# A two-block transformer in float32 on one core: order of small loads at the start, and places of interruptions in matmul units

## What was changed

The condition that lets a hook run in a merged unit becomes "in the upper pass" for every tile; before, hooks of tiles 0 and 1 ran in the first pass of the half and those of tiles 2 and 3 in its second. Hooks of the cross attention, of the by-tile MLP and of the `fq` unit get other places. ScalarE makes the row sums (squares) of x and the pads ahead of the copy of the bias row. GpSimd waits for the last of the first weight chunks, loads cols, lam and mem, and then waits for the bias row and stores it. ScalarE waits for that store before it writes `pool_t`, which shares memory with the row.

```diff
@@ unit_m
-                        if part is parts[j // 2] and (b, j) in hooks:
+                        if part is upper and (b, j) in hooks:
@@ cross
-            unit_m(u + 1, XT, (2, 3, 0, 1), hooks={(0, 2): both(scores, 0, 1), (1, 1): both(turns, 0, 1),
+            unit_m(u + 1, XT, (2, 3, 0, 1), hooks={(0, 3): both(scores, 0, 1), (1, 0): both(turns, 0, 1),
                                                    (1, 3): both(values, 0, 1)})
@@ mlp
-                    transposes_late = {**second, (1, 1): lambda: hidden_turned(0)}
+                    transposes_late = {**second, (1, 1, 2) if m == 2 else (1, 1): lambda: hidden_turned(0)}
                     unit_x(u, XT, (0, 1), n, transposes_late)
-                    unit_m(u + 1, XT, (2, 3, 6, 7), hooks={(0, 1): lambda: hidden_turned(1)})
+                    unit_m(u + 1, XT, (2, 3, 6, 7), hooks={(0, 2): lambda: hidden_turned(1)})
@@ tensor program
-        unit_x(UNIT["fq"], XT, (2, 3), hooks={(1, 0): forget_turned, (1, 1): forget_sums})
+        unit_x(UNIT["fq"], XT, (2, 3), hooks={(1, 0, 1): forget_turned, (1, 1): forget_sums})
@@ scalar program
-        act.wait_ge(*fill("bias_row"))
-        act.activation(bias_row[0:4, :], bank("bias_row")[0:4, 0:384], ACT.Copy).then_inc(*free("bias_row"))
         act.dma_start(gain, d["gains"][1:2, :].to_broadcast((P, D))).then_inc(loaded["gain_mem"], 16)
...
             act.activation(pad[:, 64:], ident[:, 0:120], ACT.Copy).then_inc(pad_set, 1)
+        act.wait_ge(*fill("bias_row"))
+        act.activation(bias_row[0:4, :], bank("bias_row")[0:4, 0:384], ACT.Copy).then_inc(*free("bias_row"))
...
         stream(UNIT["l0_k"])
+        act.wait_ge(bias_stored, 16)
@@ gpsimd program
-        gp.wait_ge(*read("bias_row"))
-        gp.dma_start(row_dram, bias_row[0:4, :]).then_inc(bias_stored, 16)
+        gp.wait_ge(chunk_landed[HC - 1], 16)
         gp.dma_start(cols[:, :], d["cols"]).then_inc(loaded["consts"], 16)
         gp.dma_start(lam_in, d["lam"].to_broadcast((P, 4, 64))).then_inc(loaded["lam"], 16)
         for t in range(T):
             gp.dma_start(mem_rows[:, t, :], d["mem"][t * P:(t + 1) * P, :]).then_inc(loaded["mem"], 16)
+        gp.wait_ge(*read("bias_row"))
+        gp.dma_start(row_dram, bias_row[0:4, :]).then_inc(bias_stored, 16)
```

## The program it belongs to

```python
mem_n = rms_norm(mem, mem_norm_g)
for l in range(2):
    hn = rms_norm(h, norm_mix_g[l])
    h = h + (even_mixer(hn, ...) if l == 0 else odd_mixer(hn, ...))
    h = h + cross_attention(rms_norm(h, norm_xattn_g[l]), mem_n, wq, wkv, wo)
    h = h + sq_relu_mlp(rms_norm(h, norm_mlp_g[l]), w1, w2)      # (relu(h @ w1))**2 @ w2
x = rms_norm(h, final_norm_g)
# second block: adaLN modulation, forgetting attention + retention, MLP of 4096
h = _rms(x) * (1 + scale_m) + shift_m
...
x = x + gate_f * (square(relu(h @ w_mlp_in)) @ w_mlp_out)

# in even_mixer: q, k, v, u = split(h @ w_in); bias by distance from rel_bias; 
lam = exp(sum(lq1 * lk1)) - exp(sum(lq2 * lk2)) + lambda_init
o = diff_attention(q1, q2, k1, k2, v, lam, bias_dist)
```

## The kernel as it stood

| | |
|---|---|
| median of 3 runs | 1090.54 us (1088.89 to 1091.45) |
| the profiled execution's own time | 1090.96 us |
| its span in the profile | 1089.1 us |
| TensorE (PE) busy | 1077.3 us, 99% |
| VectorE (DVE) busy | 729.4 us, 67% |
| ScalarE (ACT) busy | 521.9 us, 48% |
| GpSimd (POOL) busy | 63.8 us, 6% |
| DMA over the span | 225.16 MB, mean 207 GB/s |
| chain that ended last | PE 95%, DVE 2%, ACT 1%, DMA 1% |

### One profiled run, no edit

The page is one execution under the profiler, slowest core; times in us unless marked ns, Lnnn a source line. Parts: engine busy times, 40 slices in busy tenths (PEclk is TensorE's granted clock), DMA queues, the critical chain, the costliest instruction groups (busy, mean ns, idle before and its releaser), DMA issues.

```text
span 1089.1 us, 14074 instructions
## 1 busy us (share of the span) xinstructions
PE 1077.3 (99%) x5867; PEld 931.6 (86%) x5867; DVE 729.4 (67%) x789; ACT 521.9 (48%) x598; POOL 63.8 (6%) x111
## 2 busy tenths in 40 slices
PE   9899999999999999999999999999999999999998
PEld 8888898898888888998887888888788887888886
DVE  4767565477878676766646777869767488574654
ACT  5555555354534445344545353544565465453441
POOL 1201000000000000000001000000201010000000
PEclk9999999999999999999999999999999999999999
DMA  9934563466786746554545778674334473655531
GB/s 367 343 142 174 193 213 116 174 213 251 269 331 219 297 158 220 189 192 162 205 150 207 275 261 333 215 301 182 120 144 165 152 253 119 227 194 193 193 116 39
DMA packets 33071, 225.16 MB, mean 207 GB/s; under 512 B 4288, under 2 KB 4484, under 8 KB 8560
## 3 DMA queue, kind: packets, MB, share of 16 engines
q1 hardware_dynamic: 26784, 187.97, 47.0%
q0 software_dynamic: 5824, 35.64, 9.1%
q10 hardware_dynamic: 400, 0.64, 0.2%
HBM read 223.16 MB, written 1.87 MB: 207 GB/s over the span
## 4 chain that ended last, share of the span: by engine, by line
PE 95%; DVE 2%; ACT 1%; DMA 1%; issue 0%; POOL 0%; ACTq 0%; DVEq 0%
PE ps L544 48%; PE ps L509 19%; PE ps L496 10%; PE ps L516 10%; PE ps L820 1%; PE ps L841 1%; PE ps L676 1%; PE ps L605 1%; DMA work<-in_lam 1%; DVE lo L1699 1%; PE ps L984 0%; PE ps L1030 0%; PE ps L686 0%; PE ps L615 0%; ACT hi L1176 0%
## 5 line engine op out<-in xcount | busy, mean ns | idle before, releaser
L1699 DVE TENSOR_TENSOR lo<-raw,hi 128x2048 fp32r<-128x2048 f32 x158 | 360.9, 2288 | 154.7 <-ACT hi L1176 154.5
L1176 ACT ACTIVATE hi<-raw 128x2048 fp32r<-128x2048 f32 x158 | 302.1, 1914 | 249.0 <-PE ps L544 142.0
L544 PE MATMUL ps<-hi,yt_hi 128*128 128x512 f32 x544 | 213.4, 392 | 0.0
L509 PE MATMUL ps<-xt,hi 128*128 128x512 f32 x896 | 212.4, 391 | 0.0
L544 PE MATMUL ps<-hi,yt_lo 128*128 128x512 f32 x544 | 211.7, 389 | 0.0
L544 PE MATMUL ps<-lo,yt_hi 128*128 128x512 f32 x544 | 211.7, 389 | 0.0
L509 PEld LDWEIGHTS ps<-xt,hi 128*128 128x128 f32 x896 | 166.1, 188 | 33.1
L544 PEld LDWEIGHTS ps<-hi,yt_lo 128*128 128x128 f32 x544 | 102.1, 188 | 21.2
L544 PEld LDWEIGHTS ps<-lo,yt_hi 128*128 128x128 f32 x544 | 102.2, 188 | 20.9
L544 PEld LDWEIGHTS ps<-hi,yt_hi 128*128 128x128 f32 x544 | 102.2, 188 | 20.9
L544 PE MATMUL ps<-hi,xt 128*128 128x512 f32 x352 | 117.6, 400 | 0.1
(11 more groups left out here) (280 smaller groups left out, 1099.8 us busy)
## 6 DMA issues: line engine op xcount, KB each, us to landing
raw<-in_weights SPq DMA_DIRECT2D x174, 1024.0 KB, 4.9
work<-in_w_ada POOLq DMA_DIRECT2D x16, 1536.0 KB, 7.7
work<-in_gains POOLq DMA_DIRECT2D x6, 512.0 KB, 4.1
work<-mod_rows POOLq DMA_DIRECT2D x6, 512.0 KB, 5.5
raw<-in_weights SPq DMA_DIRECT2D x4, 512.0 KB, 7.5
h<-in_x SPq DMA_DIRECT2D x2, 512.0 KB, 4.3
work<-in_pool SPq DMA_DIRECT2D x1, 1024.0 KB, 9.8
work<-in_mem POOLq DMA_DIRECT2D x2, 512.0 KB, 10.7
```

The lines of the kernel that those rows point to most:

```text
L509: mm = pe.matmul(ps[:, banks[j], :], hi[:, POS[(u, b)] % RING, k, j * P:(j + 1) * P], flat(x[2][:, b * HC + k]), start=(b == 0 and k == 0) ...
L544: mm = pe.matmul(ps[:, n, :], xs[:, c, t * P:(t + 1) * P], ws[:, slot, k, :], start=(first and k == 0 and i == 0), stop=(last and k == HC ...
L1176: act.activation(hi[:, p % RING], raw[:, p % RING], ACT.Copy).then_inc(hi_ready, 1)
L1699: dve.tensor_tensor(lo[:, p % RING], raw[:, p % RING], hi[:, p % RING].bitcast(F32), ALU.subtract)\
```

## Forecast, written ahead of the run

TensorE, busy 99% of the span, was taken as the bound; only its waits could go: 2.8 + 1.0 + 1.8 + 0.2 = 5.8 us, of which 5.4 kept: 1090.54 - 5.4 = 1085.1 us, within 1083.0 to 1088.0.

## On the chip

The edit saved 0.76% of the run time.

The changed kernel takes 1082.12 us (median of 4 runs, 1081.90 to 1082.39) against 1090.59 us (4 runs, 1088.89 to 1091.45): 8.5 us less, a ratio of 0.9924 with a 95% interval of 0.9907 to 0.9942.

The account below looks back on a forecast made before the run.

Parts of the forecast that it names:

- The late load: At the start: lambda load issued some 10 us earlier, so VectorE's refill comes before TensorE asks and its 2.8 us wait goes.
- The price of that wait: At the start, TensorE's wait for VectorE's subtraction: counted as gone whole, 2.8 us.
- The interruptions: At hooks: transposes come later, so TensorE's waits vanish; 1.0 us, up to 1.8 us and 0.2 us.
- 1.0 us in the cross attentions: Cross attention: scores about 1.9 us earlier, probability transposes about 1.4 us later; two waits of 0.5 us vanish.
- 1.8 us at the hidden rows: Hidden rows' transposes come 0.9 to 1.4 us later against waits of at most 0.8 us: up to 1.8 us gained.
- 0.2 us at the forget rows: The forget transposes: 0.2 us gained.
- The cut for what might go wrong: Of the summed 5.8 us, 5.4 kept: a hidden wait may stay in part or a short one open behind a moved hook.
- The fear of contention: At the start, 1 MB of mem delays a needed weight half by over 2.8 us; about 1093 us, chance of slower 0.03.

## Review

### Why the prediction was right about the waits, and what it missed behind and beside them

**The main cause.** The kernel became 8.5 us faster, 1090.59 to 1082.12 us, because TensorE, which bounds it, no longer stands still: once for 3.1 us at the start, with a stretch at half clock behind it that costs 1.5 us more, and eight times, counted by the waits of its weight loads, at interruptions, for 4.8 us in all. An interruption is a piece of other work, mostly transposes of what VectorE has just made, that TensorE does in the middle of a product with weights; in the wrong place it has to stand until VectorE is done. Each half was run by itself: the new order at the start alone took 4.7 us off (1091.14 to 1086.47 us), the new places of the interruptions alone 4.6 us (to 1086.54 us). The two add up to 9.3 us and not to 8.5 because the kernel before had a median of 1091.14 us beside them and of 1090.59 us beside the whole change; in the traces the spans are 4.3, 4.2 and 8.6 us shorter.

**The late load: right.** The forecast said that GpSimd held the lambda vectors' load behind the bias row, that VectorE and ScalarE stood behind it in order, and that TensorE stood 2.8 us for a subtraction. After, the load goes out at 12.60 instead of 23.36 us, the subtraction is done at 26.9 us, and the wait is gone. GpSimd's order alone took 4.1 us off, so ScalarE's order of row sums and copy is not what did it.

**The price of that wait: wrong, one of the two steps that failed.** The forecast took "the whole 2.8 us as gone" and nothing else; it had no term, and no rival, for the clock behind the wait. The granted clock in the stretch behind the wait, 36 to 39 us, was 0.51, so TensorE went on at 1.2 GHz and did 16 matmuls where it does 28 at 2.4 GHz. Matmul for matmul that cost 1.49 us, and the wait from start to start 3.09 us: the term was 4.58 us, not 2.8. That the clock fell because TensorE stood idle is shown: with 11 products of zeros put into the idle stretch the clock stayed at 1.00 and the kernel was 1.8 us faster, though it did more. That agrees with the Trainium skill, "TensorE: Matmul & The Clock Gate", section "What's actually happening", which says that an idle TensorE falls to 1.2 GHz and has to be busy again before it gets 2.4 GHz. The chain that ended last already had the sign in the kernel before: 24 matmuls in 4.63 us behind the wait, 0.19 us each, where 72 further on took 8.63 us, 0.12 us each (start us, us, what):

```profile
35.79 4.63 PE ps L496 x24
...
40.86 8.63 PE ps L496 x72
```

**The interruptions: right in kind, wrong in size, 3.0 us for 4.8 us.** This is the other step that failed, and it is short by as much, 1.8 us. The forecast said that the transposes, done later, find VectorE ready and that the waits vanish; after, none of these waits is left, and no new one opened. The size came from the waits of PE, 1.0 us in the cross attentions, 1.8 us at the hidden rows, 0.2 us at the forget rows. Laid side by side the traces give 2.03, 2.45 and 0.29 us. The PE rows count from the modelled end of the last matmul, which is drawn 0.39 us long where the next one could start 0.23 us behind it, so each wait loses some 0.16 us in them and the shortest are not there at all. The weight loads' waits at the same places were 2.1, 3.1 and 0.6 us, more than the gain at each. With the places of the cross attentions alone the kernel took 1.7 us less, and each of the two gained 1.0 us in the trace. The hidden rows and the forget rows were not run alone; their shares stand on the traces.

**The cut for what might go wrong: wrong.** The forecast took 0.4 us off its sum of 5.8 us for a wait that might stay. None stayed.

**The fear of contention: did not come.** The forecast's way to a slower kernel was that the 1 MB of mem, loaded among the first weights, delays a half that TensorE needs. The halves do come later: two that land at 23.0 and 31.0 us before land at 27.7 and 33.5 us after, and ScalarE stands 2.50 and 3.86 us for landings, as its timeline after shows:

```profile
27.72 1.91 ACT L1176 ACTIVATE hi<-raw 128x2048 fp32r<-128x2048 f32 x1 [2.50 <-DMA raw<-in_weights]
33.50 1.92 ACT L1176 ACTIVATE hi<-raw 128x2048 fp32r<-128x2048 f32 x1 [3.86 <-DMA raw<-in_weights]
```

But the copies and subtractions behind them end at 32.0 and 37.7 us, and TensorE, which had no wait, did not need them before. The delay came out of the ring's lead. How much of it is due to mem, and how much to the other early loads, no run here shows.

**What the forecast could not know.** 0.73 us of the changed trace were lost at its very start, before any changed instruction acts, and the kernel before varies by 2.1 us over 21 runs: nine took 1089.97 to 1090.46 us, one 1090.81 and eleven 1091.14 to 1092.07, and why it has two such groups no run here shows. Neither explains a gain of 8.5 us.

### What to carry to other kernels

Price a wait of TensorE from start to start of its matmuls, with the weight loads' waits as a check (3.0 us for the long one, which cost 3.09; 5.8 us at the interruptions, which cost 4.77), and look at the granted clock in the stretch behind it: a wait of 2.8 us by its row cost 4.6 us here. On a queue that works in order, a small load behind one that waits for TensorE holds all that stands behind it; find such loads by who waits for them, not by their size. And before an interruption is put between tiles, compare the place with the time at which its operands are ready; doing the transposes an estimated 0.9 to 1.4 us later (tiles of 0.91 us) cost nothing here and gave 1.0 us in each cross attention and 2.5 us at the hidden rows.

### What the runs showed of the hardware

An idle stretch of 2.6 to 2.8 us by the PE rows was enough to halve the clock behind it. The half clock was in all three traces that have the wait (before, the places alone, the cross attentions alone) and in none of the four without it (the whole change, the start alone, GpSimd's order alone, the filled wait). The mean granted clock of the executions says nearly the same: 0.998 in 43 of the 44 of those three kernels that have it on record, and 0.999 or 1.000 in all 24 of the other four. The one exception is a run of the kernel before at 1.000; it took 1089.97 us, the least of its 21 but only 0.1 us under the next. Its trace is not kept, so whether TensorE stood less there, or stood and kept its clock, is open.

TensorE's clock comes up at varying times at the start. The first eight transposes of x, timeline of PE before:

```profile
5.18 1.13 PE L660 MATMUL ps<-ident,h 128*128 128x128 f32 x8
```

and after:

```profile
5.18 1.86 PE L660 MATMUL ps<-ident,h 128*128 128x128 f32 x8
```

The trace's clock record has the full level from 5.4 us on before and from 6.9 us on after, and everything behind is 0.73 us later. The kernels with the start's change alone (0.2 us), the new places alone (0.8 us) and GpSimd's order alone (0.5 us) lost other amounts there, all of it before 7 us and so before GpSimd's first changed load at 11.88 us. The same section of the Trainium skill's "TensorE: Matmul & The Clock Gate" says that the number of slow matmuls at a kernel's start varies from run to run; these traces agree.
